# Value projections in units of 512 columns, and a reordered recurrence, in a two-block transformer kernel

**Profile.** The page is one execution under the profiler, slowest core; times in us unless marked ns, Lnnn a source line. Parts: engine busy times, 40 slices in busy tenths (PEclk is TensorE's granted clock), DMA queues, the critical chain, the costliest instruction groups (busy, mean ns, idle before and its releaser), DMA issues.

```text
span 1910.3 us, 24209 instructions
## 1 busy us (share of the span) xinstructions
PE 1878.6 (98%) x9610; PEld 1552.7 (81%) x9610; DVE 924.9 (48%) x1207; ACT 721.8 (38%) x991; POOL 162.5 (9%) x140
## 2 busy tenths in 40 slices
PE   9999999998999999999999999999999989999998
PEld 7888888887678898888888888878888768888887
DVE  4444432447676555544443236554756364444313
ACT  6223221354534444522222124545674453222222
POOL 0000000214340200200000002000100030000000
PEclk9999999999999999999999999999999989999999
DMA  6333322332113233333332224333422323332322
GB/s 178 90 108 88 105 93 88 110 110 67 50 63 132 89 106 93 88 97 101 88 110 88 90 86 136 100 100 100 129 81 89 88 66 88 98 99 88 110 89 78
DMA packets 219428, 184.20 MB, mean 96 GB/s; under 512 B 7686, under 2 KB 202331, under 8 KB 219355
## 3 DMA queue, kind: packets, MB, share of 16 engines
q1 hardware_dynamic: 218656, 183.13, 31.5%
q10 hardware_dynamic: 698, 0.05, 0.0%
HBM read 172.67 MB, written 2.10 MB: 91 GB/s over the span
## 4 chain that ended last, share of the span: by engine, by line
PE 91%; DVE 4%; ACT 2%; issue 1%; POOL 1%; DMA 0%; SPq 0%; DVEq 0%; ACTq 0%; POOLq 0%
PE bank L526 25%; PE bank L527 25%; PE bank L528 25%; PE bank L703 6%; PE bank L573 1%; PE bank L999 1%; PE bank L575 1%; PE bank L574 1%; ACT w_hi L1099 1%; PE bank L983 1%; DVE w_lo L1588 1%; DVE n_lo L1597 1%; POOL hgrn_suffix L481 1%; PE bank L969 1%; PE bank L968 0%
## 5 line engine op out<-in xcount | busy, mean ns | idle before, releaser
L1588 DVE TENSOR_TENSOR w_lo<-w_raw,w_hi 128x2048 fp32r<-128x2048 f32 x160 | 367.3, 2296 | 727.1 <-ACT w_hi L1099 727.0
L526 PE MATMUL bank<-n_hi,w_hi 128*128 128x512 f32 x1760 | 703.8, 400 | 10.7 <-DVE n_lo L1597 9.2
L528 PE MATMUL bank<-n_hi,w_lo 128*128 128x512 f32 x1760 | 688.9, 391 | 0.0
L527 PE MATMUL bank<-n_lo,w_hi 128*128 128x512 f32 x1760 | 688.8, 391 | 0.0
L1099 ACT CAST w_hi<-w_raw 128x2048 fp32r<-128x2048 f32 x160 | 305.4, 1909 | 602.9 <-PE bank L528 526.1
L526 PEld LDWEIGHTS bank<-n_hi,w_hi 128*128 128x128 f32 x1760 | 332.2, 189 | 83.5 <-issue 11.5
L528 PEld LDWEIGHTS bank<-n_hi,w_lo 128*128 128x128 f32 x1760 | 332.0, 189 | 70.0
L527 PEld LDWEIGHTS bank<-n_lo,w_hi 128*128 128x128 f32 x1760 | 332.5, 189 | 68.7 <-issue 3.4
L526 PE MATMUL bank<-h_hi,w_hi 128*128 (+1 forms) x352 | 137.3, 390 | 0.2
L464 POOL TENSOR_TENSOR sum_squares<-sum_squares,sq 128x512 f32<-128x512 f32 x35 | 60.5, 1728 | 904.2 <-ACT sq L1114 901.0
L527 PE MATMUL bank<-h_lo,w_hi 128*128 (+1 forms) x352 | 137.1, 389 | 0.0
(11 more groups left out here) (304 smaller groups left out, 1964.9 us busy)
## 6 DMA issues: line engine op xcount, KB each, us to landing
w_raw<-in_w_in SPq DMA_DIRECT2D x68, 512.0 KB, 4.6
w_raw<-in_ffn_down SPq DMA_DIRECT2D x44, 512.0 KB, 4.0
w_raw<-in_ffn_gate SPq DMA_DIRECT2D x43, 512.0 KB, 4.0
w_raw<-in_ffn_up SPq DMA_DIRECT2D x43, 512.0 KB, 5.2
w_raw<-in_w_gate SPq DMA_DIRECT2D x22, 512.0 KB, 4.0
w_raw<-in_w_up SPq DMA_DIRECT2D x22, 512.0 KB, 5.2
w_raw<-in_w_down SPq DMA_DIRECT2D x22, 512.0 KB, 3.9
w_raw<-in_w_kv_mem SPq DMA_DIRECT2D x16, 512.0 KB, 4.4
```

The lines of the kernel that those rows point to most:

```text
L526: pe.matmul(acc, w_hi, x_hi, start=start, stop=False)
L527: pe.matmul(acc, w_hi, x_lo, start=False, stop=False)
L528: return pe.matmul(acc, w_lo, x_hi, start=False, stop=stop)
L1588: dve.tensor_tensor(wlo[par][:, :], raw[par][:, :], whi[par][:, :].bitcast(F32), ALU.subtract).then_inc(w_lo_ready, 1)
```

**Timings so far.**

- time, median of 3: 1911.81 us (1910.36 to 1914.36)
- profiled execution, own time: 1912.14 us
- its span: 1910.3 us
- mean granted clock of TensorE: 0.994
- TensorE busy: 1878.6 us (98%)
- VectorE busy: 924.9 us (48%)
- ScalarE busy: 721.8 us (38%)
- GpSimd busy: 162.5 us (9%)
- TensorE's share of the chain that ended last: 91%

**Reference program.**

```python
def first_block(x, mem, ...):                     # x: 1 x 512 x 1024, mem: 1 x 256 x 1024, float32
    x = x + 0.5 * swiglu(rms_norm(x, ...), ...)   # 2816 hidden
    z = rms_norm(x, mix_norm) @ w_in              # 7 groups of 512 columns: q f i(value) g b c u
    f = lb + (1 - lb) * sigmoid(zf); kk = 1 - f; q = silu(zq) * 128 ** -0.5
    o_h = hgrn2(q, kk, zi, log(f))                # gated linear recurrence, 4 heads of 128
    y_hgrn = rms(o_h) * g_h * silu(zg)
    y_conv = zb * causal_depthwise_conv(zc * zu, conv_w)          # 3 taps
    x = x + concat(y_hgrn, y_conv) @ w_out
    qm, (km, vm) = rms_norm(x) @ w_q_mem, split(rms_norm(mem) @ w_kv_mem)   # 4 heads of 256
    x = x + softmax(qm km' / 16) vm @ w_o_mem
    x = x + 0.5 * swiglu(rms_norm(x, ...), ...)
    return rms_norm(x, final_norm)

def second_block(x, ...):
    mq, mk, mv, dq, dk, dv, ga, gb = split(rms_norm(x) @ w_in_2)   # 6 x 512 columns, 2 x 1024
    ya = moba_attention(mq, mk, mv)               # 8 heads of 64
    yb = rms(diff_attention(dq, dk, dv, lam))     # 4 heads, two maps each, values of 128
    x = x + rms_norm((sigmoid(ga) * (ya @ w_branch_a) + sigmoid(gb) * (yb @ w_branch_b)) @ w_out)
    return x + rms_norm(swiglu(rms_norm(x), ...))
```

**Change tried.** Two units of 256 value columns become two units of one 512-column block, each with half of the contraction (4 of 8 chunks); both accumulate in the same banks, one per tile of 128 tokens. This is done in all three places with values. In the second mixer the first pair of value units moves from places 4, 5 to 2, 3. The evictions of values follow a new semaphore, tile by tile, in the second unit of a pair. In the recurrence the memory norm's root and scaling are done at unit 2 in place of 4 (its partition sum is a hook inside unit 3), its rounding at unit 3 in place of 5; the zeros of the score tile are written by GpSimd; the first level's decays and products of a head are issued one unit body earlier, and so is the sixth level's product; in attention some steps of the third and fourth head move a unit later. Cut to the core:

```diff
+ATT_BANK = (0, 2, 0, 0, 2, 0, 2, 2)
-MIX2_COLS = [256 * j for j in (0, 2, 1, 3, 4, 5, 6, 8, 7, 9)] + ...
+MIX2_COLS = [256 * j for j in (0, 2, 4, 5, 1, 3, 6, 8, 7, 9)] + ...
+MIX1_VALUES, MIX2_VALUES = (4, 5), (2, 3, 10, 11)
...
+            def load_values(u, w, part, c0):
+                slot_free(u % 2, u // 2)
+                v = k_major(w)[:, 4 * part:4 * part + 4, c0:c0 + 512]
+                load(u % 2, [((0, W // 2, 2), v[:, 0:2]), ((W // 2, W, 2), v[:, 2:4])])
...
+            pool.wait_ge(mem_turned, 4)
+            pool.memset(pt[:, :], 0.0).then_inc(pt_zero, 1)
             for h in range(HEADS):
                 hgrn_sums(h)
...
-            def dense_tokens(u, pair, xh, xl, tiles, hooks=None):
+            def dense_values(u, part, first_bank, xh, xl, tiles, hooks=None, free=None):
                 unit_split(u)
                 s = u % 2
-                per = tiles // 2
                 for i in range(tiles):
-                    acc = bank[pair + i // per][:, (i % per) * 256:(i % per) * 256 + 256]
-                    for k in range(C):
-                        t0 = slice(i * P, i * P + P)
-                        w0 = slice(k * 256, k * 256 + 256)
-                        pe.matmul(acc, xh[:, k, t0], whi[s][:, w0], start=(k == 0), stop=False)
+                    if free is not None and i == 2:
+                        pe.wait_ge(*free)
+                    acc, t0 = bank[first_bank + i][:, :], slice(i * P, i * P + P)
+                    for kk in range(4):
+                        k, w0 = 4 * part + kk, slice(kk * 512, kk * 512 + 512)
+                        begin, end = part == 0 and kk == 0, part == 1 and kk == 3
+                        pe.matmul(acc, xh[:, k, t0], whi[s][:, w0], start=begin, stop=False)
                         pe.matmul(acc, xl[:, k, t0], whi[s][:, w0], start=False, stop=False)
-                        mm = pe.matmul(acc, xh[:, k, t0], wlo[s][:, w0], start=False, stop=(k == C - 1))
+                        mm = pe.matmul(acc, xh[:, k, t0], wlo[s][:, w0], start=False, stop=end)
...
+            def hgrn_values(i):
+                if i < TT - 1:
+                    act.wait_ge(v_done, VALUES_BEFORE["mix1"] + i + 1)
+                act.activation(hv[:, i, :], bank[i][:, :], ACT.Copy, scale=small[:, RTOK + i:RTOK + i + 1]).then_inc(m1_act, 1)
...
                     if v == 4 + 2 * h:
-                        hgrn_decays(h, range(5))
-                    if v == 5 + 2 * h:
-                        hgrn_decays(h, range(5, 6))
+                        hgrn_decays(h, range(1, 2))
+                        if v == 4:
+                            hgrn_values(0)
+                            hgrn_values(1)
+                        hgrn_decays(h, range(2, 6))
...
+                    if v == 3 + 2 * h:
+                        hgrn_decays(h, range(1))
...
-                if v == 4:
+                if v == 2:
                     dve.wait_ge(mem_rstd, 2)
                     for c in range(C):
                         dve.scalar_tensor_tensor(memt[:, c, :], memt[:, c, :], gain("mem_norm", c), ...)
-                if v == 5:
+                if v == 3:
                     dve.wait_ge(mem_hi_ready, 1)
                     dve.tensor_tensor(mnlo[:, :, :], memt[:, :, :], mnhi[:, :, :].bitcast(F32), ALU.subtract).then_inc(mem_ready, 1)
-                    dve.memset(pt[:, :], 0.0).then_inc(pt_zero, 1)
...
-                    if v == 4 + 2 * h:
-                        hgrn_levels(h, range(5))
-                    if v == 5 + 2 * h:
-                        hgrn_levels(h, range(5, LEVELS))
-                        near_scores(h)
+                if v in (5, 7, 9, 11):
+                    hgrn_levels((v - 5) // 2, range(6, LEVELS))
+                    near_scores((v - 5) // 2)
+                if v in (3, 5, 7, 9):
+                    hgrn_levels((v - 3) // 2, range(1))
+                if v in (4, 6, 8, 10):
+                    hgrn_levels((v - 4) // 2, range(1, 3))
...
+                    hgrn_levels((v - 4) // 2, range(5, 6))
```

More of the change, by code:

```diff
@@ L78 @@
 MIX1_COLS = [z + 256 * j for z in (ZQ, ZF, ZI, ZG, ZC, ZU, ZB) for j in range(2)]
-MIX2_COLS = [256 * j for j in (0, 2, 1, 3, 4, 5, 6, 8, 7, 9)] + [256 * j for j in range(10, MIX2_UNITS)]
+MIX2_COLS = [256 * j for j in (0, 2, 4, 5, 1, 3, 6, 8, 7, 9)] + [256 * j for j in range(10, MIX2_UNITS)]
+MIX1_VALUES, MIX2_VALUES = (4, 5), (2, 3, 10, 11)
 X_LOAD, X_FFN1, X_MIX1, X_ATT, X_FFN2, X_FINAL, X_MIX2 = range(7)
@@ L281, in two_blocks @@
         pair_hi, pair_ready = sem("pair_hi"), sem("pair_ready")
+        v_done = sem("v_done")
         m2_act, m2_dve, m2_tanh = sem("m2_act"), sem("m2_dve"), sem("m2_tanh")
@@ L307, in m1_emptied @@
             if v < 6:
-                return m1_act, 4 * (v - 3)
+                return m1_act, 2 * (v - 3)
             if v < MIX1_UNITS:
@@ L313, in m2_emptied @@
         def m2_emptied(v):
-            if v in (4, 5, 10, 11):
-                return m2_act, 4 * (v - 3 if v < 6 else v - 7)
-            return m2_dve, 2 * (v + 1 - 2 * (v > 5) - 2 * (v > 11))
+            if v in MIX2_VALUES:
+                return m2_act, 2 * (v - 1 if v < 4 else v - 7)
+            return m2_dve, 2 * (v + 1 - 2 * (v > 3) - 2 * (v > 11))
+        VALUES_BEFORE = {"mix1": 0, "att0": 3, "att1": 4, "moba": 5, "diff": 8}
         def y1_order(v):
@@ L401, in _ @@
             for j, c0 in enumerate(MIX1_COLS):
-                load_square(U_MIX1 + j, a["w_in"][0], 0, c0)
+                if j in MIX1_VALUES:
+                    load_values(U_MIX1 + j, a["w_in"][0], j - MIX1_VALUES[0], MIX1_COLS[MIX1_VALUES[0]])
+                else:
+                    load_square(U_MIX1 + j, a["w_in"][0], 0, c0)
                 if j == 1:
@@ L413, in _ @@
                 else:
-                    load_square(U_ATT + p, a["w_kv_mem"][0], 0, D + 256 * h)
+                    load_values(U_ATT + p, a["w_kv_mem"][0], h % 2, D + 512 * (h // 2))
             for j in range(SQUARE_UNITS):
@@ L418, in _ @@
             for j, c0 in enumerate(MIX2_COLS):
-                load_square(U_MIX2 + j, a["w_in_2"][0], 0, c0)
+                if j in MIX2_VALUES:
+                    load_values(U_MIX2 + j, a["w_in_2"][0], j % 2, MIX2_COLS[j - j % 2])
+                else:
+                    load_square(U_MIX2 + j, a["w_in_2"][0], 0, c0)
                 if j == 1:
@@ L561, in dense @@
                         hooks[n]()
-            def dense_tokens(u, pair, xh, xl, tiles, hooks=None):
+            def dense_values(u, part, first_bank, xh, xl, tiles, hooks=None, free=None):
                 unit_split(u)
                 s = u % 2
-                per = tiles // 2
                 for i in range(tiles):
-                    acc = bank[pair + i // per][:, (i % per) * 256:(i % per) * 256 + 256]
-                    for k in range(C):
-                        t0 = slice(i * P, i * P + P)
-                        w0 = slice(k * 256, k * 256 + 256)
-                        pe.matmul(acc, xh[:, k, t0], whi[s][:, w0], start=(k == 0), stop=False)
+                    if free is not None and i == 2:
[5 more added lines that the diff above has]
+                        pe.matmul(acc, xh[:, k, t0], whi[s][:, w0], start=begin, stop=False)
                         pe.matmul(acc, xl[:, k, t0], whi[s][:, w0], start=False, stop=False)
-                        mm = pe.matmul(acc, xh[:, k, t0], wlo[s][:, w0], start=False, stop=(k == C - 1))
-                        if i == tiles - 1 and k == C - 1:
+                        mm = pe.matmul(acc, xh[:, k, t0], wlo[s][:, w0], start=False, stop=end)
+                        if kk == 3 and i == tiles - 1:
                             mm.then_inc(unit_done, 1)
-                        if hooks and k % 2 and (2 * i + k // 4) in hooks and k % 4 == 3:
-                            hooks[2 * i + k // 4]()
+                        elif end:
+                            mm.then_inc(v_done, 1)
+                        if hooks and kk % 2 and (2 * i + kk // 2) in hooks:
+                            hooks[2 * i + kk // 2]()
             def sum_over_partitions(g, b=7, w=0):
@@ L804, in hgrn_out @@
                 pe.wait_ge(scores_act, 3 * h + 3)
-                pe.wait_ge(m1_act, 8)
+                pe.wait_ge(m1_act, TT)
                 for j in range(TT):
@@ L813, in hgrn_sum, with mem_sum @@
                 pe.matmul(bank[6][:, :], ones[:, :], osq[:, :], start=True, stop=True).then_inc(o_summed, 1)
+            def mem_sum():
+                pe.wait_ge(memsq_ready, 4)
+                pe.matmul(bank[4][:, 0:MEM], ones[:, :], memsq[:, 0, :], start=True, stop=True).then_inc(mem_summed, 1)
             def hgrn_hooks(v):
@@ L818, in then @@
                     return lambda: what(*args)
-                hooks = {}
+                hooks = {1: mem_sum} if v == 3 else {}
                 for h in range(HEADS):
@@ L845, in _ @@
                 hooks = hgrn_hooks(v)
-                if v in (4, 5):
```

(166 more changed lines are left out.)

4 lines of the change are left out of this document (2 added, 2 removed).

**Effect.** Faster: a run takes 0.85% less time than it did.

The changed kernel takes 1895.79 us (median of 4, 1894.26 to 1898.07) against 1912.16 us for the kernel before beside it: ratio 0.9915, 95% interval 0.9898 to 0.9932. That is 16 us faster, where 66 us were forecast. The profiled execution of the changed kernel is the fastest of its four (mean granted clock 0.997, the others 0.995 to 0.996), so the two profiles lie 17.8 us apart.

A forecast was written before the change was run, and what follows sets the result against it. The prediction took TensorE to bound the kernel (busy 98% of the span) and summed 1911.8 - 68.8 (value projections) + 3 (new attention waits) = 1846 us, range 1834 to 1861 us.

The forecast's parts named there:

- 68.8 us leave the stream: Value projections on TensorE: 768 instructions of 256 columns, 218.9 us, become 384 of 512 at 391 ns, about 150.1 us.
- I take these to balance within a few microseconds: Recurrence: about 19 us less ahead of TensorE's first head, against earlier levels, moved memory norm and VectorE without zeros; net nothing.
- 10.7 us of waits: Recurrence, kernel before: TensorE loses 5.4 and 5.3 us waiting for VectorE's level operands.
- I add 3 us of new waits: Attention: four units fall from about 14 to 9.4 us, softmax chain and weight splits unchanged behind them; 3 us added.
- the way named to the other side: Recurrence: ScalarE delays level decays, stalling TensorE some 6.5 us in each of four heads' three bodies (78 us); 1921 us; slower 0.03.

**Why the prediction was wrong.**

**The main cause.** The changed kernel is 16 us faster (1912.16 to 1895.79), and about four fifths of that is the new order of work in the recurrence. With that order alone, in the kernel before, it took 1900.63 us against 1913.36, 12.7 us less; with the wide value units alone it took 1909.99, 3.4 us less. The prediction had put the whole gain on the value units and nothing on the order. The direction came out as forecast, but the larger part of the gain came from a term that stood at nothing in the sum; that part was luck.

**The step that failed: "68.8 us leave the stream".** The prediction multiplied the number of instructions by their mean duration: 768 of 283 to 291 ns before, 384 of 391 ns after. The durations hold in the trace after (389 to 402 ns). But instructions on TensorE overlap, and what fills the engine is the distance between two starts. Inside a value unit that is 120 ns for 256 columns and 227 ns for 512. The same columns pass in both forms, so only 768 x 0.120 - 384 x 0.227 = 5.0 us can go. The stages show a little less: attention fell by 0.9 us and the second mixer by 1.9, both also with the value units alone, and the first mixer by 1.2 between the order alone and the whole change; 4.0 us together. The profile of the kernel before could have warned: its three rows of 1760 matmuls each, the dense units, alone add up to 703.8 + 688.9 + 688.8 = 2081.5 us, more than the 1878.6 us that TensorE is busy. And before the change a plain stretch of 20 us (length, then TensorE's busy time and count first) held 90 instructions of "390 ns", which is one every 0.222 us:

```profile
820.00:840.00 20.00, 20.00 (x90) 16.58 (x89) 9.76 (x10) 6.18 (x6) 0.00 (x0) 1.00 0.38 103
```

The Trainium skill, "TensorE: Matmul & The Clock Gate", section "Step-by-step: what each phase is for", says that the drain of one matmul overlaps the fill of the next, so that a stream is spaced by its columns and not by its latency. This trace agrees: starts 120 and 227 ns apart beside lengths of 283 and 390 ns.

**"I take these to balance within a few microseconds": wrong.** The prediction let the earlier levels, the earlier memory norm and the zeros on GpSimd cancel against shorter value units in front. The value units in front were never 19 us shorter (two units of 9 us would make 18; by the distances they are 2 x (96 x 0.120 - 48 x 0.227) = 1.2 us shorter), so there was nothing to pay back. The reordering removed most of what the recurrence lost: TensorE's idle time between 410 and 610 us fell from 10.6 to 1.6 us. Ahead of TensorE's two longest waits VectorE was late with level operands because other work stood ahead of them in its order: the low part of the memory norm (2.3 us) and the zeros (2.2 us) in front of the first head's sixth level, convolution and a weight split in front of the last head's. Putting norm and zeros back in the changed kernel brought one wait of 2.5 us and lengthened the first mixer by 5.4 us; putting levels and convolution back brought one of 3.1 us and a small one, and lengthened it by 5.6 us. In both the clock fell behind the wait.

**What the waits cost beyond themselves was not in the sum.** The prediction counted 10.7 us of waits. Before the change the granted clock also fell to 0.50 (1.2 GHz) just behind two of them, at 476 and at 566 us, which lost 3.4 us more; the changed kernel shows no fall there. So in the profiled execution the recurrence had about 14 us to give, not 10.7.

**"I add 3 us of new waits" in attention: wrong, and small.** No such wait appeared; the stage fell from 136.99 to 136.07 us.

**What held.** TensorE does bound the kernel, and what left its stream left the end: 9.0 us of idling, 3.4 us of clock and 1.2 us of values make 13.6 of the 14.0 us by which the first mixer became shorter. ScalarE's waits for value tiles inside the next unit, the way named to the other side, did not make TensorE wait: its only two waits left there, 1.5 us together, are for VectorE, and the same two stand in the kernel with the order alone.

**What to carry to other kernels.**

Price TensorE work by the distance between starts in the timeline, or by a stretch's length over its instruction count, never by the mean duration of a row. Merging two matmuls into one with twice the columns saved here only 2 x 120 - 227 = 13 ns a pair. When the bounding engine is nearly full, look instead at its few waits: see what stands ahead of the late operand in the order of the engine that makes it, move it out of the way, and look whether the granted clock falls behind the wait, as that adds to its price.

**What the runs showed of the hardware.**

A short wait of TensorE can cost more in clock than in idling. With norm and zeros put back, an idle stretch of 2.5 us, at 457 to 460 us, was followed by a granted clock of 0.50 to 0.55 up to 466 us, some 3.1 us lost while TensorE worked. At 0.50 (1.2 GHz) the matmuls of 512 columns started every 0.43 us instead of 0.227. In the kernel before, the idle stretch of 3.0 us ahead of 563 us was followed by only 4 us at 0.54 to 0.61, 1.7 us lost. After a wait of 1.8 us there, ahead of 475 us, the clock fell too; after one of 2.2 us, ahead of 460 us, it stayed at 1.00. What a wait adds in this way is thus not fixed by its length.
